# Folding a head norm's weight into its scaling, five small operations on VectorE in place of one large on VectorE and one on GpSimd

## The diff under test

The weight `qkgain` was multiplied into `qk_raw` by one GpSimd operation, and the inverse root by one VectorE operation over all 5 heads. Now VectorE does both at once, in one operation per head (the inverse root as a per-partition scalar). `var_dve` goes ahead of `vlo_dve`. Retention's last transposes go behind output tile 8 instead of tile 3.

```diff
@@ scale_dve
             dve.wait_ge(sw_rsq, REST * (i + 1))
-            dve.wait_ge(sw_gain, i + 1)
-            dve.tensor_tensor(qkn, qk_raw[:],
-                              hrs[:].unsqueeze(2).to_broadcast([P, SW_NH, SW_DH]), ALU.mult).then_inc(sw_norm, 1)
+            dve.wait_ge(sw_raw, i + 1)
+            if isinstance(g, int) and i == 0:
+                dve.wait_ge(sw_const, 16 * (SW_NH + 2))
+            for a in range(SW_NH):
+                last = dve.scalar_tensor_tensor(qkn[:, a, :], qk_raw[:, a, :], hrs[:, a:a + 1], qkgain[:, a, :],
+                                                ALU.mult, ALU.mult)
+            last.then_inc(sw_norm, 1)
             dve.wait_ge(sw_norm, i + 1)
@@ rope_sw_pool
-            if isinstance(g, int) and i == 0:
-                pool.wait_ge(sw_const, 16 * (SW_NH + 2))
-            pool.wait_ge(sw_raw, i + 1)
-            pool.tensor_tensor(qk_raw[:], qk_raw[:], qkgain[:], ALU.mult).then_inc(sw_gain, 1)
             pool.wait_ge(sw_var, 3 * (i + 1))
@@ sw_steps, VectorE
                         run(qkT_dve, g, s, 1)
+                        var_dve(eng, g, s)
                         vlo_dve(eng, g, s)
-                        var_dve(eng, g, s)
@@ TensorE
-            out_pe(pe, 0, 0, lambda m: y_transpose(pe, HEADS - 1, NCH - 1) if m == 3 else None)
+            out_pe(pe, 0, 0, lambda m: y_transpose(pe, HEADS - 1, NCH - 1) if m == 8 else None)
```

## The computation

```python
def sliding_window_attention(h, positions, w_in, q_gain, k_gain, sinks, w_out):
    q, k, v = jnp.split(h @ w_in, [SWA_HEADS * dh, (SWA_HEADS + SWA_KV_HEADS) * dh], axis=-1)
    q = rope(rmsnorm(q.reshape(b, s, SWA_HEADS, dh), q_gain), positions)
    k = rope(rmsnorm(k.reshape(b, s, SWA_KV_HEADS, dh), k_gain), positions)
    ...   # scores over the current and the previous block of 128, softmax with a sink, times v, times w_out

def retention(h, positions, w_in, w_out):
    ...
    y = o.reshape(b, s, RET_V) * jax.nn.silu(g.astype(jnp.float32))
    return y.astype(h.dtype) @ w_out
```

## Where the time went without the edit

| what | value |
|---|---|
| time, median of 3 | 2542.68 us (2542.17 to 2542.9) |
| profiled execution: time, span | 2544.05 us, 2542.3 us |
| share of the span busy: TensorE, VectorE, ScalarE, GpSimd | 98%, 71%, 40%, 13% |
| 1600 to 1900 us, within the attention (300 us): TensorE, VectorE, GpSimd busy | 285.35, 252.17, 138.29 us |
| VectorE, two score-mask operations in a row (L2370): mean of one, both together in one step | 680 ns, 1.28 us |
| GpSimd, product with the weight (L2442) in the attention: mean of one | 886 ns |

### One profiled run, no edit

How to read it: one execution, slowest core, us unless ns; L and a number is a source line. 1 busy time by engine, 2 the same in 40 slices (tenths; PEclk the granted TensorE clock), 3 DMA queues, 4 the chain that set the end, 5 groups by cost and what they waited for, 6 DMA issues and landing times. The chain is left out here.

```text
span 2542.3 us, 35354 instructions
## 1 busy us (share of the span) xinstructions
PE 2480.3 (98%) x11593; PEld 2075.6 (82%) x11593; DVE 1798.5 (71%) x3095; ACT 1011.4 (40%) x1816; POOL 341.7 (13%) x667
## 2 busy tenths in 40 slices
PE   8999999999999999999999988999999999999999
PEld 6888888878778888888888877888877888888887
DVE  6545444454478877777877778888888777687775
ACT  6222322232323444443333345555565444423332
POOL 2102011021000300000000055444431000000000
PEclk9999999999999999999999999999999999999999
DMA  6112022120170334438444111011014344554413
GB/s 205 38 50 75 13 59 66 50 79 10 50 273 34 125 108 165 165 124 317 146 164 151 45 37 27 17 42 36 24 61 139 138 143 173 215 215 166 166 34 100
DMA packets 195069, 269.80 MB, mean 106 GB/s; under 512 B 22225, under 2 KB 104433, under 8 KB 194930
## 3 DMA queue, kind: packets, MB, share of 16 engines
q1 hardware_dynamic: 192626, 263.85, 30.3%
q10 hardware_dynamic: 2304, 4.20, 0.4%
HBM read 190.41 MB, written 77.60 MB: 105 GB/s over the span
## 5 line engine op out<-in xcount | busy, mean ns | idle before, releaser
L533 PE MATMUL ps<-bh,uw_hi 128*128 128x512 f32 x880 | 343.4, 390 | 4.9 <-DVE uw_lo L875 2.3
L535 PE MATMUL ps<-bh,uw_lo 128*128 128x512 f32 x880 | 342.8, 390 | 0.0
L534 PE MATMUL ps<-bl,uw_hi 128*128 128x512 f32 x880 | 342.8, 390 | 0.0
L533 PE MATMUL ps<-opB_hi,opA_hi 128*128 128x512 f32 x784 | 305.0, 389 | 0.0
L534 PE MATMUL ps<-opB_lo,opA_hi 128*128 128x512 f32 x784 | 305.0, 389 | 0.0
L535 PE MATMUL ps<-opB_hi,opA_lo 128*128 128x512 f32 x784 | 305.0, 389 | 0.0
L720 DVE TENSOR_TENSOR xT<-ps,xT 128x512 f32<-128x512 f32 x256 | 172.8, 686 | 80.3 <-PE ps L535 75.8
L533 PE MATMUL ps<-aT_hi,wd_hi 128*128 128x512 f32 x504 | 200.7, 398 | 4.7 <-DVE xT L720 4.7
L533 PEld LDWEIGHTS ps<-bh,uw_hi 128*128 128x128 f32 x880 | 165.6, 188 | 40.3 <-issue 6.3
L1452 DVE TENSOR_TENSOR xT<-ps,xT 128x512 f32<-128x512 f32 x196 | 131.5, 685 | 94.1 <-PE ps L535 94.1
L534 PE MATMUL ps<-aT_lo,wd_hi 128*128 128x512 f32 x504 | 196.8, 391 | 0.0
(11 more groups left out here) (333 smaller groups left out, 5653.8 us busy)
## 6 DMA issues: line engine op xcount, KB each, us to landing
blkB<-t_dram SPq DMA_DIRECT2D x42, 1024.0 KB, 5.5
raw<-in_w_up SPq DMA_DIRECT2D x64, 512.0 KB, 4.7
raw<-in_ret_w_in SPq DMA_DIRECT2D x48, 512.0 KB, 4.9
blkA<-in_w_down SPq DMA_DIRECT2D x24, 1024.0 KB, 7.6
t_dram<-xn SPq DMA_DIRECT2D x72, 256.0 KB, 2.0
xT<-x_dram SPq DMA_DIRECT2D x24, 512.0 KB, 6.8
t_dram<-h SPq DMA_DIRECT2D x48, 256.0 KB, 2.1
y_dram<-xn SPq DMA_DIRECT2D x32, 256.0 KB, 2.3
```

Of the source, the lines that this page charges most:

```text
L533: pe.matmul(bank, ah, bh, start=(begin and i == 0), stop=False, skip_group_check=not begin)
L534: pe.matmul(bank, ah, bl, start=False, stop=False, skip_group_check=not begin)
L535: last = pe.matmul(bank, al, bh, start=False, stop=(i == len(pairs) - 1), skip_group_check=not begin)
```

## Expected

TensorE was taken to bound the kernel; slack absorbed most added scaling time, leaving +3 to +4 us in nine waiting steps against small gains, a sum of 0 to +2 us: 2543.2 us, between 2538.5 and 2547.5.

## Measured

The edit cost 0.53% of the run time.

The changed kernel takes 2556.81 us (median of 4 runs, 2555.96 to 2557.61) against 2542.79 us before in the same session: 1.0053 times as long, with an interval of 1.0041 to 1.0066. It is about 14 us slower. The profiled execution has a span of 2554.6 us against 2542.3 us, 12.3 us more.

The account below looks back on a forecast made before the run.

Parts of the forecast that it names:

- the slack: Ordinary attention step: GpSimd finishes kr at 1710.64, TensorE needs it at 1711.18; about half a microsecond absorbs most added time.
- The bound: Whole kernel: TensorE bounds it, busy 98% of the span, so the change counts only where TensorE waits.
- The size of the five operations: VectorE's scaling in each attention step: five operations take 0.8 to 1.2 us against 0.49, 0.3 to 0.7 us more.
- The idle 0.35 us: VectorE's idle time before aT_lo in an attention step: it keeps the softmax behind it nearly in place.
- The nine steps that already waited for `kr`: Attention steps where TensorE already waits for kr, 10.7 us in all: each grows 0.3 to 0.5 us, together +3 to +4 us.
- The strongest way to a slower kernel: The five do not overlap, take 1.42 us; kr comes 0.93 us later in all 32 steps: some +17 us, 2560 us.
- The small gains: Attention: variance fills VectorE's 2.2 us wait for the value copy, GpSimd reaches early inverse roots sooner; together perhaps -2 us.
- the later transposes: Retention's output projection: moving to tile 8 removes a 1.74 us TensorE wait, but a second wait lengthens; perhaps 0.5 us remains.

## Afterwards

### Why the prediction was wrong

The main cause of the outcome: scaling by five operations of 64 columns takes VectorE 1.07 us in place of 0.49 us in each of the 32 attention steps, and that time stands ahead of both GpSimd's rotation and the end of the softmax, on which TensorE waits. With the one scaling operation put back and all else of the change kept, the kernel took 2541.82 us; with the five put alone into the kernel before, 2557.1 us, against 2542.79 before and 2556.81 after.

The step that failed is the slack. The prediction found that the rotation's last write (`kr`) came half a microsecond before TensorE needed it, and that VectorE stood idle for 0.35 us ahead of the low part of the output; so it put the loss of the ordinary steps at nothing. They lost 0.30 us each, 4.5 us over the 15 steady steps. The slack of `kr` was there, but TensorE also needs the probabilities, and that path the prediction did not measure. Lines of ScalarE (probabilities, high part of the queries) and then of TensorE (transposes of keys and of probabilities) in a steady step, before:

```profile
1743.75 0.91 ACT L2309 ACTIVATE xn<-xn,rden 128x256 f32<-128x256 f32 x2 [0.80 <-DVE rden L2398]
...
1744.98 0.37 ACT L2317 ACTIVATE qT_hi<-ps 128x256 fp32r<-128x256 f32 x1
```

```profile
1744.55 0.27 PE L2230 MATMUL ps<-ident,kr 128*128 128x128 f32 x1
1744.66 0.27 PE L2231 MATMUL ps<-ident,kr 128*128 128x128 f32 x1
1744.77 1.04 PE L2250 MATMUL ps<-ident,xn 128*128 128x128 f32 x8
```

and after:

```profile
1752.54 0.91 ACT L2309 ACTIVATE xn<-xn,rden 128x256 f32<-128x256 f32 x2 [1.17 <-DVE rden L2398]
...
1753.76 0.37 ACT L2317 ACTIVATE qT_hi<-ps 128x256 fp32r<-128x256 f32 x1
```

```profile
1753.09 0.27 PE L2230 MATMUL ps<-ident,kr 128*128 128x128 f32 x1
1753.20 0.27 PE L2231 MATMUL ps<-ident,kr 128*128 128x128 f32 x1
1753.50 1.09 PE L2250 MATMUL ps<-ident,xn 128*128 128x128 f32 x8
```

Before, ScalarE's last probability ends at 1744.66 and TensorE takes the probabilities up at 1744.77, in its own rhythm: 0.11 us behind the transpose before, which itself began 0.11 us behind the one before it. After, TensorE takes them up 0.05 us behind ScalarE's end (1753.45), so the softmax had some 0.06 us of slack, not half a microsecond. The probabilities now come 0.34 us later in the step, and TensorE starts their transposes 0.30 us behind the transpose before, in place of 0.11. That is 0.19 of the 0.32 us by which the step grew; the rest lies in pieces of about 0.05 us around these transposes and those that need `kr`. The list of waits hides this: from 1500 to 2000 us of the kernel after it names only two waits of TensorE for ScalarE's probabilities.

Point by point:

- **The bound.** That TensorE sets an ordinary step was right for the kernel before: its instructions followed one another there without a gap, and the same 11.02 us came back when the one scaling operation did. It did not stay so. From VectorE's first operation on the transposed queries through the softmax and ScalarE's high parts to the same operation of the next step runs a loop that was almost as long: its one wait for TensorE was the high part of the queries, which started 0.05 us behind the end of TensorE's transposes (1744.93 to 1744.98). After, it starts 0.29 us behind (1753.47 to 1753.76): the loop no longer waits for TensorE, and TensorE waits for the loop.
- **The size of the five operations** was right: 0.8 to 1.2 us was estimated, 1.07 us measured.
- **The idle 0.35 us** did take up most of the 0.58 us, as predicted: counted from VectorE's first operation on the transposed queries, the denominator starts only 0.11 us later (8.79 in place of 8.68 us). What was not seen is that the denominator then falls on GpSimd's rotation, which the longer scaling delayed by 0.54 us, and is held until a GpSimd operation ends: 0.41 us in place of 0.18. 0.11 and 0.23 make the 0.34 us by which the probabilities start later (9.45 in place of 9.11 us).
- **The nine steps that already waited for `kr`** were the right place to look, but their term was too small: 0.3 to 0.5 us each, 3 to 4 us in all, was predicted, and their waits grew from 10.7 to 17.9 us, by 7.2. With the 4.5 us of the steady steps that is 11.7 of the 12.3 us by which the profiled span grew. In the three steps that follow a change of group the wait grew by 1.01, 1.03 and 1.07 us. Of that, 0.58 us is the longer scaling; nearly all the rest is a write of `kr` that ran beside VectorE's forming of the probabilities and took 0.71 to 0.76 us in place of 0.25.
- **The strongest way to a slower kernel**, 2560 us, was near in size (2556.81) by luck: it needed 1.42 us for the five and a `kr` late in all 32 steps. 1.07 us was enough, and in the steady steps the probabilities made most of the loss.
- **The small gains** (variance sooner, GpSimd's product gone) and **the later transposes** were rightly put at little: with all three and one scaling operation the kernel was the same as before, 0.9996 (0.9987 to 1.0006). In retention's projection, TensorE's waits went from 3.05 to 2.55 us, the half microsecond predicted, and even that is below the scatter of the next marker.

That VectorE's time counts by its place was shown by a single reduction, which holds VectorE for 0.58 us as the five did beyond the one, put into the kernel with one scaling operation (2541.82 us): ahead of the scaling the kernel took 2553.34 us, behind the sine part, where it no longer delays the rotation, 2545.36 us. How much of these 11.5 us comes from the later rotation itself and how much from operations that shut each other out stays open: when the denominator alone was kept from waiting, by one input in PSUM, the probabilities shut out GpSimd's last write of `kr` instead (0.70 us in place of 0.25), and the kernel took 2558.59 us.

### What to carry to other kernels

Before a delay is called free, measure the slack of every path that runs into the engine that sets the step, not of the nearest alone: here `kr` came half a microsecond early and the probabilities 0.06 us. The slack is what is left between a path's end and the start of what needs it, less the hand-over that the same pair shows when it does wait. Short waits of TensorE can be missing from a list of waits, so compare the distances from start to start. Splitting one operation of 320 columns into five of 64 to save another engine's work more than doubled its time (1.07 against 0.49 us), and where it stands in the queue decided whether 0.58 us more per step cost 11.5 us or 3.5. When VectorE and GpSimd both work from SBUF, a delay on one also changes which of their operations meet, so check short operations whose duration has changed.

### What the runs showed of the hardware

A VectorE product or sum with two inputs in SBUF and a GpSimd operation hold each other up here. In the attention of the kernels before and after (1500 to 1890 us), 241 such pairs overlap in the trace, and in all but one the one that started later ended at the same time or later, however small it was; with a VectorE input in PSUM the later one ended first in 562 of 1267 pairs. A sum of 4 columns took 0.41 us in place of 0.18 and ended 0.02 us behind GpSimd's operation in all 23 long cases of the kernel after; a GpSimd write of 32 columns took 0.70 us in place of 0.25 beside a VectorE product of 512. With one of its inputs in PSUM the same sum took 0.15 us beside the same GpSimd operation. The Trainium skill, "SBUF — State Buffer", section "SBUF: two separate sides", states this as an exclusive lock on a port pair that VectorE and GpSimd share, held for the whole instruction, where VectorE takes part if it has two SBUF inputs and GpSimd's operation reads SBUF; these runs agree, with the numbers above.

Five operations of 64 columns in a row took 1.07 us, 0.20 us from one to the next, though each alone is listed with 279 ns; an operation of 320 columns took 0.49 us. The Trainium skill, "VectorE: DVE Perf Modes", section "The TRN2 errata — SBUF-src ops pay a fixed extra latency per instruction", states that many small operations pay a fixed cost each; the trace agrees in kind.
